# A mixture-of-experts step: the expert slots in another order

### What is the reference?

```python
def dense_swiglu(h, w_in, w_out):
    gate, up = jnp.split(h @ w_in, 2, -1)          # 1024 -> 2 x 3584
    return (jax.nn.silu(gate) * up) @ w_out        # 3584 -> 1024

def moe_swiglu(h, router, w_in, w_out):
    logits = (h @ router).astype(jnp.float32)
    top_val, top_idx = lax.top_k(logits, TOP_K)    # 2 of 8
    gates = jax.nn.softmax(top_val, -1)
    combine = jnp.einsum('blk,blke->ble', gates, jax.nn.one_hot(top_idx, N_EXP, dtype=jnp.float32)).astype(h.dtype)
    out = dense_swiglu(h, w_in[0], w_out[0]) * combine[..., 0:1]
    for e in range(1, N_EXP):
        out = out + dense_swiglu(h, w_in[e], w_out[e]) * combine[..., e:e + 1]
    return out
```

### What does the change do?

The slot numbers stand in another order, 64, 128, 64, 96, 64, 96, 64, 96, and the permutation gives the four least filled experts the even places and the four fullest the odd ones. The number of slots for each rank is unchanged, and so are the loads, the ring and the products.

```diff
--- before.py
+++ after.py
@@ -1853,7 +1853,7 @@
                 norm(PAIRS - 1)
                 dve_link.sync(dve)
         WIDE, MID, HALF = T, 3 * T // 4, T // 2
-        MAIN_CAPS = [WIDE, HALF] + [MID, HALF] * 3
+        MAIN_CAPS = [HALF, WIDE] + [HALF, MID] * 3
         REST_CAPS = [WIDE] * NE
 
         drop(NCONST[2])
@@ -1975,7 +1975,7 @@
 
                 for h in range(2):
                     dve_link.last(dve, V.tensor_tensor(perm[:, h:NE:2, :], tokr.unsqueeze(1).broadcast_to([P, NE // 2, NE]),
-                                                       cc("iota")[:, 4 * h:4 * h + 4].unsqueeze(2).broadcast_to([P, NE // 2, NE]),
+                                                       cc("iota")[:, 4 - 4 * h:8 - 4 * h].unsqueeze(2).broadcast_to([P, NE // 2, NE]),
                                                        ALU.is_equal))
                 dve_link.sync(dve)
                 dve_link(dve, V.tensor_tensor(tmp8, perm, rows(cc("iota")[:, 0:NE]), ALU.mult))
```

### What did one profiled run look like?

One profiled execution on the slowest core, in us unless ns is written; L12 is line 12 of the kernel. 1 busy time (PEld: TensorE's weight loads), 2 busy tenths in 40 slices (PEclk: granted clock), 3 DMA queues, 4 the chain that ended last, 5 costly groups with the idle time before them and its releaser, 6 DMA issues. The chain is left out here.

```text
span 1934.1 us, 40334 instructions
## 1 busy us (share of the span) xinstructions
PE 1782.0 (92%) x18321; PEld 1403.6 (73%) x18321; DVE 533.0 (28%) x1222; ACT 293.3 (15%) x637; POOL 72.2 (4%) x109
## 2 busy tenths in 40 slices
PE   6996888899999898788897999999999999999995
PEld 3884677778888687677785444579966997589853
DVE  5436667530000347266633000100000000000002
ACT  1112333110000133323311000010010001000101
POOL 0002322000000000000000000000000000000000
PEclk9998999999999899888896999999999999999999
DMA  9809542224342342000006987999999999999993
GB/s 391 324 25 426 211 176 89 98 87 160 145 159 103 158 158 87 7 13 13 13 7 253 396 300 301 418 427 425 419 422 427 425 426 418 427 427 425 407 428 165
DMA packets 37133, 492.55 MB, mean 255 GB/s; under 512 B 4379, under 2 KB 4540, under 8 KB 7452
## 3 DMA queue, kind: packets, MB, share of 16 engines
q1 hardware_dynamic: 36956, 489.90, 61.8%
HBM read 487.53 MB, written 2.36 MB: 253 GB/s over the span
## 5 line engine op out<-in xcount | busy, mean ns | idle before, releaser
L2106 PE MATMUL bank<-ring,arena 128*32 128x128 f32 x2016 | 227.6, 273 | 0.0
L2103 PE MATMUL bank<-ring,arena 128*32 128x384 f32 x2016 | 224.8, 487 | 1.9 <-DMA ring<-in_experts 1.9
L2106 PEld LDWEIGHTS bank<-ring,arena 128*32 128x32 f32 x2016 | 217.9, 110 | 0.0
L2098 PE MATMUL bank<-ring,arena 128*64 128x256 f32 x1792 | 204.8, 381 | 3.2 <-DMA ring<-in_experts 3.2
L2098 PEld LDWEIGHTS bank<-ring,arena 128*64 128x64 f32 x1792 | 126.2, 137 | 80.6 <-issue 22.6
L2301 DVE TENSOR_TENSOR arena<-bank,arena 128x256 f32<-128x256 f32 (+2 forms) x56 | 28.5, 508 | 546.1 <-PE bank L2106 154.8
L1380 PE MATMUL bank<-arena,ring 128*128 128x256 f32 x704 | 155.2, 382 | 4.0 <-DVE arena L327 3.8
L1380 PEld LDWEIGHTS bank<-arena,ring 128*128 128x128 f32 x704 | 134.0, 191 | 24.4 <-issue 4.1
L2256 ACT ACTIVATE arena<-bank 128x256 f32<-128x256 f32 (+2 forms) x56 | 25.3, 452 | 698.3 <-PE bank L2106 293.8
L1501 PE MATMUL bank<-arena,ring 128*128 128x256 f32 x512 | 116.2, 390 | 6.0 <-DVE arena L327 3.8
L1501 PEld LDWEIGHTS bank<-arena,ring 128*128 128x128 f32 x512 | 99.9, 196 | 23.9 <-issue 5.9
(11 more groups left out here) (392 smaller groups left out, 2213.3 us busy)
## 6 DMA issues: line engine op xcount, KB each, us to landing
ring<-in_experts SPq DMA_DIRECT2D x168, 2048.0 KB, 20.2
ring<-in_stream SPq DMA_DIRECT2D x61, 2048.0 KB, 11.5
xT<-in_xT SPq DMA_DIRECT2D x1, 1024.0 KB, 7.8
arena<-in_s0gd SPq DMA_DIRECT2D x4, 256.0 KB, 3.2
out_sgd<-arena SPq DMA_DIRECT2D x4, 256.0 KB, 2.5
out_y<-arena SPq DMA_DIRECT2D x4, 256.0 KB, 2.5
arena<-in_masks SPq DMA_DIRECT2D x1, 832.0 KB, 6.2
arena<-in_hfw SPq DMA_DIRECT2D x1, 544.0 KB
```

What stands on the lines that cost most here:

```text
L2098: mm = nc.tensor.matmul(out[HALF * x:HALF * x + HALF, 0:256], h[:, j, 0:HALF], w[:, j, 256 * x:256 * x + 256], start=start, stop=stop, til ...
L2103: nc.tensor.matmul(out[lo:hi, 0:3 * P], h[:, j, lo:hi], w[:, j, 0:3 * P], start=start, stop=stop, tile_position=(0, lo), skip_group_check= ...
L2106: mm = nc.tensor.matmul(out[MID:P, r * P:(r + 1) * P], h[:, j, 32 * r:32 * r + 32], w[:, j, 3 * P:4 * P], start=(start and r == 0), stop=s ...
```

### What were the times without the change?

| what | value |
|---|---|
| time, median of 3 runs | 1934.85 us (1932.8 to 1935.49) |
| span of the profiled execution | 1934.1 us |
| TensorE matmul busy | 1782.0 us (92%) |
| weight tiles of the experts | 168 of 2048 KB |
| first expert product starts | 1047.55 us |
| one step, from one SiLU to the next: 128 slots | 21.04 us (1133.48 to 1154.52) |
| the same, 96 slots | 17.40 us (1318.38 to 1335.78) |
| the same, 64 slots | 11.73 us (1223.72 to 1235.45) |
| copying out a result on ScalarE: 64 slots | 1.20 us |
| the same, 96 slots | 0.49 + 0.84 + 0.49 + 0.84 us |
| last TensorE product of the last expert ends | 1910.4 us |
| last tokens' scatter on TensorE starts | 1911.80 us |

### Did it help?

The kernel now needs 0.98% more time.

| kernel | median us | runs | span of the profiled execution |
|---|---|---|---|
| before | 1933.82 (1931.81 to 1935.49) | 4 | 1934.1 |
| after | 1954.35 (1952.72 to 1956.79) | 4 | 1952.4 |

The ratio is 1.0098, 95% interval 1.0079 to 1.0117: slower, by more than the forecast 8 us and outside its range. (The 1934.85 us given earlier are the first three of the four runs of before.)

A forecast was written before the change was run, and what follows sets the result against it. One matrix engine and one weight-tile stream (4.9 us a tile) run against each other through a seven-tile ring. Terms: +12.5 - 6.5 + 1.5 to 2.5, about +8 us, giving 1943 us, between 1938 and 1948; slower 0.85.

The forecast's parts named there:

- the engine's own work is the same: Whole expert stage: the matrix engine's own work was taken as unchanged by the new order, adding nothing to the sum.
- three pairs follow as before: Behind the 128-slot expert, which fills the ring as before: the three pairs were taken over unchanged, adding nothing.
- first 64-slot expert starves: Start of expert stage: the 21st tile lands at 1137 us, the engine alone arrives near 1125; loses 12 to 13 us.
- last 64-slot expert no longer waits: Far end of the expert stage: the last 64-slot expert's waits for tiles are given back, 6 to 7 us.
- the end behind the last product: Kernel end: copying out a 96-slot result takes 2.7 us in place of 1.2, unhidden; adds 1.5 to 2.5 us.
- The strongest case that I named for the other side: Expert stage: seven early loads feed the first expert, both sets of waits vanish, 1930 us; faster 0.06, within 0.2% 0.09.

### Why was the prediction wrong: the direction and the main cause were right, the size was less than half?

I forecast +8 us (1943 us) and the change cost 20.5 us in the medians, 18.3 us in the profiles. From the first expert product to the end the profiles differ by 17.8 us. The steps that failed are terms of the sum: the starved start was put 2.5 us too low, the end at 1.5 to 2.5 us where it cost 4.5, and two terms were put at nothing ("the engine's own work is the same", "three pairs follow as before") that cost 2.4 and 1.7 us.

The main cause of the loss: the kernel now begins its experts with a 64-slot one, which uses a tile of weights in about 3.7 us while the stream delivers one every 4.9 us, and at that moment the stream is less than two tiles ahead. The first expert took 93.5 us to reach the second expert's first product. With the tiles of that expert loaded at half their size and nothing else changed (its result is then left out in part), the same products took 78.5 us and the kernel fell from 1954.35 to 1938.17 us. That is 15.0 of the 17.8 us. And with only the first two experts swapped and the old end kept, the kernel was already at 1951.04 us, 15.2 us over before in the profiles. Before, the 128-slot expert, at 7.0 us a tile, gave the stream time to fill the ring, and the price was paid only at the far end, and a smaller one.

The steps of the forecast, term by term:

| term | forecast us | measured us | shown by |
|---|---|---|---|
| first 64-slot expert starves | +12.5 | +15.0 | half-size tiles in the first expert |
| last 64-slot expert no longer waits | -6.5 | -5.8 | half-size tiles in the last expert of the kernel before |
| waits in the later pairs | 0 | +1.7 | the two profiles, step by step: 5.4 us after, 3.7 us before |
| the end behind the last product | +1.5 to 2.5 | +4.5 | 23.7 us before, 28.2 us after |
| work of the engine | 0 | +2.4 | what is left of 17.8 us; 1.5 us shown, scatters beside other steps |
| sum | about +8 | +17.8 | |

**The starved expert: right in kind, 2.5 us short.** The forecast let the stream begin at 1034.5 us and land the 21st tile 21 x 4.9 us later, at 1137 us. It came into use at 1141.57 us: the loads were issued at 1034.79 us and 21 x 4.90 us had passed, so 3.9 us lie between the issue and the time from which full pace counts. The forecast had read its start off the DMA share of 10 us of the kernel before (0.55), and bytes and readiness both lag behind that. From the issue to 1038 us the stream moved 194 GB/s, at a share of 0.69, which is 1.8 us lost against 428 GB/s; and when the 21st tile came into use the stream had moved 45.0 MB since the issue, where 21 tiles are 44.0 MB, so about 2.1 us passed between its bytes and its use. The engine without waits would have been there 78.5 us after its first product, one microsecond later than the forecast had it, which takes a little back. The stream's pace, 4.9 us a tile, was right: 428 GB/s over the starved expert. The Trainium skill (DMA: Bandwidth & Descriptors, section Where 436 GB/s comes from) puts the limit of loads from HBM at about 358 GB/s per core and that of the SBUF ports at 435; in this trace, on one core alone, the loads run near the second figure (428 GB/s), and the first does not hold.

**What the last expert gave back: nearly right.** The forecast had 6 to 7 us, from 6.7 us of waits in two rows of the trace; 1.1 us of these lie in an earlier expert. With the last expert's tiles at half their size in the kernel before, its products ended 5.8 us sooner, counted from its first SiLU. This gain is smaller than the loss at the start. Twenty-one tiles of stream take 102.9 us and the products of the first 64-slot expert 78.5 us, so it lacks 24.4 us. The loads were issued 13.2 us before its first product, which is a head start of 9.3 or 9.4 us once the 3.9 us above are taken off, and the remaining 15.0 us were lost. At the end the lead that the wider experts had built covered all but 5.8 us.

**The pairs between were not quite as before.** The forecast took the three pairs over unchanged. The stream needs 205.8 us for a pair of experts (42 tiles at 4.90 us) and the engine without waits 206.4 us, so the lead is just kept, and small differences show: the 64-slot experts of the later pairs and the step behind them lost 5.4 us to waits, against 3.7 us before (4.0 us in a second profile with the order of before, 4.3 us in two others with the new order). So of these 1.7 us a part may be chance.

**The end: the mechanism that was missed.** The forecast had only the longer copy of a 96-slot result, 2.66 us in place of 1.20. It did not ask what the matrix engine does in the meantime: it stands still for 2.87 us, and the granted clock went from 1.00 to 0.50, the lower of its two levels (1.2 against 2.4 GHz), just before the last scatter, which then took 6.80 us in place of 3.69. The longer copy cost 1.5 us, as forecast (a gap of 2.87 us in place of 1.38); the other 3.1 us are the slower scatter. With three products that nobody reads put into that gap, the scatter of the same 96 rows took 3.72 us at a clock of 1.00. The Trainium skill (TensorE: Matmul & The Clock Gate, section What's actually happening) says that "the default state is throttled, and activity releases the throttle"; the trace of the kernel after agrees in that the clock fell while the engine stood still and came back while it worked. But the gap alone does not decide it: with a 64-slot end and a gap of 1.38 us the scatter took 3.69 us in the kernel before, and with a gap of 1.39 us it took 5.24 us when the last expert's tiles were halved; there the clock was 1.00 through the gap and fell during the scatter. What set that difference was not found.

**The engine's own work was not quite the same.** The four scatters of an expert's result run beside the next expert's steps. A scatter lengthens a step of the 128-slot expert by 1.25 us (22.29 against 21.04) and one of a 64-slot expert by 0.87 us (11.73 against 10.86). Now the 128-slot expert has four beside it and one 64-slot expert has none: +1.5 us. The other 0.9 us were not resolved.

The strongest case that I named for the other side, that the first seven loads come early enough to feed the first expert (1930 us), did not happen: the engine waits from the seventh tile on. The run in which the first expert was fed (1938.17 us) shows what such a start would give, and it is still not faster than the kernel before (ratio 1.0013, interval 1.0001 to 1.0026), and in its profile 1.5 us longer from the first product to the end: the last expert gives back 5.8 us, but the end costs 4.4 us more, the waits in the pairs 0.6 us and the engine's other work about 2.2 us.

### What carries over to other kernels?

Where fast and slow consumers alternate on one stream through a small ring, the order decides how much of the stream's time is lost. In this kernel it was better to put the slowest consumer where the ring fills first, since it builds the lead that the fast ones spend; other orders than the three told here were not run. The waits at either end are not the same: at the start a fast consumer has only the head start of the loads to spend (it lost 15.0 us), at the end all the lead that was built on the way (it lost 5.8 us). When something longer is put at the very end of a kernel, price the copy that it exposes and also what the matrix engine's clock does while it waits for it.

### What was not expected of the hardware?

- The last scatter, of eight products, took 3.69 us in the kernel before and with only the first two experts swapped, 6.80 us in the kernel after, 6.71 us there with the first expert's tiles halved, 3.72 us with filler products ahead of it, and 5.24 us in the order of before with the last expert's tiles halved. The granted clock in it was 1.00 where it took 3.7 us, and 0.50 at its start where it took 6.80 us.
- Waits for tiles, of 0.4 to 1.3 us each, cost more than their idle time. Over the starved expert 13 of them had an idle time of 13.1 us, and the loss was 15.0 us.
- From the issue of the first load to the time from which 4.90 us a tile count, 3.9 us passed; about 1.8 us of them are a slow start of the stream (194 GB/s in its first 3.2 us).
